# Gate and up as seven block products in a hybrid decoder step on one Trainium2 core

### What does this kernel compute?

```python
z = x @ w_in                                    # retention heads and sliding-window heads
h = layer_norm(ALPHA * x + mixed @ w_out)
f = (silu(h @ w_ffn_gate) * (h @ w_ffn_up)) @ w_ffn_down
y = layer_norm(ALPHA * h + f)
```

### Which lines change?

Each weight matrix is cut into 2048 x 256 units, 22 of gate and 22 of up, which alternate. A unit is a 2 x 2 block of weights (two halves of the input features, two blocks of 128 hidden features), multiplied with the 2 x 2 blocks of h (two halves of the features, two halves of the tokens) as seven products instead of eight. A product is 8 blocks x 3 matmuls of 288 columns. Four sums of weight blocks are formed by VectorE in each unit; the seven combinations of h are formed and split once, into 14 operand buffers. Sums of products that belong together are added in one PSUM bank; ScalarE copies part sums of the bank out before the next product is added, and VectorE forms the four output blocks from these and the other banks. A ring of three slots of 128 x 1024 holds the split weights; the first six products all use slot 0.

h goes to DRAM and comes back for the down stage; f goes to DRAM pair by pair. The down product is a stage of its own behind all gate and up units, with h rows and f groups loaded again. In the layer norm GpSimd subtracts the mean in 6 of the 16 rows, VectorE in the others, and no matmul follows the rows one by one. 1 MB weight transfers replace those of 256 KB in gate and up. Each `...` is a part left out.

```diff
-LN_PIECES = (8, 10, 12, 14)
+HK = KT // 2
+PAIRS = HT // 2
+LAP = 3
+PROD = 7
+RING = 3
+DOWN_LOOPS = 4
+POOL_ROWS = 6
...
+        unit_raw = [at("unit_raw0", [P, 2, HK, 2 * P], W_OFF),
+                    at("unit_raw1", [P, 2, HK, 2 * P], 4 * OPB)]
...
+        h_dram = nc.dram_tensor("h_dram", (D, TL), F32).ap()
+        f_dram = nc.dram_tensor("f_dram", (FFN, TL), F32).ap()
...
+        def lap_unit(i, n, par):
+            return i * (2 * LAP) + (2 * (n + 1) + par)
...
+        def ring_slot(q):
+            return 0 if q < 6 else q % RING
...
+            def unit(m, par):
+                src = (w_gate, w_up)[par]
+                for kh in range(2):
+                    sp_.dma_start(unit_raw[par][:, kh], src[kh * (D // 2):(kh + 1) * (D // 2), bass.ds(m * (2 * P), 2 * P)]
+                                  .rearrange("(k p) n -> p k n", p=P)).then_inc(unit_in[par], 16)
...
+            sp_.wait_ge(piece_used, B_FFN * 4)
+            unit(0, 0)
+            for r in range(KT):
+                sp_.wait_ge(h_row, r + 1)
+                sp_.dma_start(h_dram[r * P:(r + 1) * P, :], yb[:, r, :]).then_inc(h_kept[r // HK], 16)
+            sp_.wait_ge(op_lo, 5)
+            unit(0, 1)
+            with sp_.Fori(0, LAPS) as i:
+                for n in range(LAP):
+                    for par in range(2):
+                        sp_.wait_ge(unit_lo, lap_unit(i, n, par) * PROD - PROD)
+                        unit(i * LAP + (n + 1), par)
+            sp_.wait_ge(unit_lo, S_LAST)
+            for rb_ in range(DN):
+                down(B_FFN + rb_, 0, rb_)
+            with sp_.Fori(1, GROUPS) as g:
+                with sp_.Fori(0, DN) as rb_:
+                    down(g * DN + (rb_ + B_FFN), g, rb_)
...
-            def ffn_tile(b, par, use):
-                for q in range(SLOTS):
-                    pe.wait_ge(piece_lo, b * 4 + (q + 5))
-                    if q == 0:
-                        pe.wait_ge(g_free[par], use)
-                    for n in range(2):
-                        for k in range(KP):
-                            kk = KP * q + k
-                            for w, x, one in ((wh, hh, kk == 0), (wh, hl, False), (wl, hh, False)):
-                                mm = pe.matmul(G[:, par, n, 0:NL], w[:, q, k, :], x[:, kk, n * NL:(n + 1) * NL],
-                                               start=one, stop=(kk == KT - 1 and w is wl))
-                    mm.then_inc(piece_used, 1)
...
-            def gate_up(b0, u0, m0=0):
-                with pe.Fori(m0, KP) as m:
-                    ffn_tile(m * 2 + b0, 0, m + u0)
-                    ffn_tile(m * 2 + (b0 + 1), 1, m + u0)
-            def downs(b0, u0, gs, fl_count):
-                wait_apart(pe, f_lo, fl_count)
+            def product(u, par, j, slot, first=False):
+                pe.wait_ge(unit_lo, u * PROD + (j + 1))
+                if first:
+                    pe.wait_ge(op_lo, (1, 4, 4, 4, 5, 6, 7)[j])
+                if j == 0 and not first:
+                    pe.wait_ge(block_done, u * 4 - 4)
+                elif j == 2:
+                    pe.wait_ge(part_kept, u * 3 + 1)
+                elif j == 4:
+                    pe.wait_ge(part_kept, u * 3 + 2)
+                elif j == 6:
+                    pe.wait_ge(block_done, u * 4 + 1)
+                bank = (G[:, 0, 0, 0:NL], G[:, 0, 1, 0:NL], G[:, 1, 0, 0:NL], G[:, 1, 1, 0:NL]) if par == 0 else \
+                    tuple(A[:, i, 0:NL] for i in range(4))
+                out = bank[(0, 1, 0, 2, 0, 3, 1)[j]]
+                one = j in (0, 1, 3, 5)
+                xh_, xl_ = ops_hl[j]
+                for k in range(HK):
+                    for n, (w, x) in enumerate(((uh, xh_), (uh, xl_), (ul, xh_))):
+                        mm = pe.matmul(out, w[slot][:, k, :], x[:, k, :], start=(one and k == 0 and n == 0),
+                                       stop=(k == HK - 1 and n == 2), skip_group_check=True)
+                mm.then_inc(product_done, 1)
+            for par in range(2):
+                for j in range(PROD):
+                    product(par, par, j, ring_slot(par * PROD + j), first=(par == 0))
+            with pe.Fori(0, LAPS) as i:
+                for n in range(LAP):
+                    for par in range(2):
+                        for j in range(PROD):
+                            product(lap_unit(i, n, par), par, j, ((2 * (n + 1) + par) * PROD + j) % RING)
+            def downs(g, gs):
+                wait_apart(pe, f_lo, g * KP + KP)
                 with pe.Fori(0, DN) as r:
-                    down(r + b0, gs, r * 2 + u0)
...
+                    down(g * DN + (r + B_FFN), gs, (g * DN + r) * 2 + U_FFN)
+            pe.wait_ge(block_done, 4 * (UNITS - 1))
+            pe.wait_ge(f_lo, KP)
+            for r in range(DN):
+                down(B_FFN + r, 0, U_FFN + 2 * r)
+            with pe.Fori(0, DOWN_LOOPS) as i:
+                downs(i * 2 + 1, 1)
+                downs(i * 2 + 2, 0)
...
+            def operand_hi(j, src, neg=False):
+                if neg:
+                    act.activation(ops_hl[j][0][:, :, :], src, ACT.Identity, scale=-1.0).then_inc(op_hi, 1)
+                else:
+                    act.copy(ops_hl[j][0][:, :, :], src).then_inc(op_hi, 1)
+            def weight_hi(u, par, j, slot, sets=None):
+                raw_ = unit_raw[par]
+                if j == 0:
+                    act.wait_ge(unit_in[par], sets)
+                if j in (1, 2, 3, 4):
+                    act.wait_ge(w_sum, u * 4 + (0, 2, 3, 4, 4)[j])
+                src = (raw_[:, 0, :, 0:P], raw_[:, 0, :, P:2 * P], t2[:, :, :], t2[:, :, :], t1[:, :, :],
+                       raw_[:, 1, :, 0:P], raw_[:, 1, :, P:2 * P])[j]
+                act.copy(uh[slot][:, :, :], src).then_inc(unit_hi, 1)
+            def keep_part(par, part):
+                bank = G[:, 0, 0, 0:NL] if par == 0 else A[:, 0, 0:NL]
+                c_ = (cg, cu)[par]
+                dst = (c_[:, 0, t_a], c_[:, 1, t_a], c_[:, 0, t_b])[part]
+                act.copy(dst, bank).then_inc(part_kept, 1)
+            def unit(u, par, m, slots, last_par, before=None):
+                for j in range(PROD):
+                    if before is None:
+                        act.wait_ge(product_done, u * PROD + (j - 2))
+                    else:
+                        before(j)
+                    if j == 0 and last_par is not None:
+                        keep_part(last_par, 2)
+                    elif j == 3:
+                        if par == 0:
+                            act.wait_ge(f_ready, m)
+                        else:
+                            act.wait_ge(f_out, m * 16)
+                        keep_part(par, 0)
+                    elif j == 5:
+                        keep_part(par, 1)
+                    weight_hi(u, par, j, slots[j], m * 32 + 32)
+                    if j == 3 and par == 1:
+                        act.wait_ge(block_done, u * 4)
+                        act.activation(cg[:, :, :], cg[:, :, :], ACT.Silu).then_inc(gate_act, 1)
             for r in range(KT):
                 act.wait_ge(normed, r + 1)
...
+                act.activation(yb[:, r, :], ln_t[:, r % 2, :], ACT.Identity,
+                               bias=vec[:, 3, r:r + 1], scale=vec[:, 2, r:r + 1]).then_inc(h_row, 1)
+                if r == HK:
+                    act.wait_ge(h_row, HK)
+                    operand_hi(0, yb[:, k1, t_a], neg=True)
+            act.wait_ge(h_row, KT)
+            weight_hi(0, 0, 0, 0, 32)
+            operand_hi(3, yb[:, k2_, t_b])
+            act.wait_ge(op_sum, 2)
+            operand_hi(2, yb[:, k2_, t_b])
+            act.wait_ge(op_sum, 3)
+            operand_hi(1, yb[:, k1, t_a])
+            act.wait_ge(product_done, 1)
+            weight_hi(0, 0, 1, 0)
+            operand_hi(4, yb[:, k1, t_b])
+            keep_part(0, 0)
+            act.wait_ge(product_done, 2)
+            weight_hi(0, 0, 2, 0)
+            operand_hi(5, yb[:, k2_, t_a])
+            act.wait_ge(product_done, 3)
+            keep_part(0, 1)
+            weight_hi(0, 0, 3, 0)
+            act.wait_ge(op_sum, 4)
+            operand_hi(6, yb[:, k2_, t_a])
+            for j in (4, 5, 6):
+                act.wait_ge(product_done, j)
+                weight_hi(0, 0, j, 0)
+            act.wait_ge(op_lo, 7)
+            unit(1, 1, 0, [ring_slot(PROD + j) for j in range(PROD)], 0)
...
+            def operand_lo(j, src, count, neg=False):
+                dve.wait_ge(op_hi, count)
+                h_, l_ = ops_hl[j]
+                if neg:
+                    dve.scalar_tensor_tensor(out=l_[:, :, :], in0=src, scalar=-1.0, in1=f32(h_[:, :, :]), op0=ALU.mult,
+                                             op1=ALU.subtract).then_inc(op_lo, 1)
+                else:
+                    dve.tensor_tensor(l_[:, :, :], src, f32(h_[:, :, :]), ALU.subtract).then_inc(op_lo, 1)
+            def operand_sum(out, a, b, count):
```

(174 more changed lines are left out.)

280 lines of the change are left out of this document (119 added, 161 removed).

### What does the profiler show before the change?

How to read it: one execution, slowest core, us unless ns; L and a number is a source line. 1 busy time by engine, 2 the same in 40 slices (tenths; PEclk the granted TensorE clock), 3 DMA queues, 4 the chain that set the end, 5 groups by cost and what they waited for, 6 DMA issues and landing times.

```text
span 2809.6 us, 51897 instructions
## 1 busy us (share of the span) xinstructions
PE 2692.9 (96%) x19793; PEld 2607.4 (93%) x19793; DVE 1125.7 (40%) x1885; ACT 745.6 (27%) x1388; POOL 364.5 (13%) x319
## 2 busy tenths in 40 slices
PE   6999999999999987999999999999999999999993
PEld 5989898988779987999999999999999999999993
DVE  6344343435665447223232333323232323333346
ACT  4222232324442225222222222222222222222223
POOL 4102021213430477000000000000000000000002
PEclk9999999999999998999999999999999999999997
DMA  5223232331222221222222222222222222222231
GB/s 162 85 77 113 81 106 86 104 100 52 63 61 71 71 75 49 83 82 82 83 82 82 82 83 83 83 80 86 82 82 81 84 82 82 82 83 83 83 110 68
DMA packets 411227, 235.23 MB, mean 84 GB/s; under 512 B 14848, under 2 KB 404432, under 8 KB 409696
## 3 DMA queue, kind: packets, MB, share of 16 engines
q1 hardware_dynamic: 401936, 204.00, 25.1%
q0 software_dynamic: 8512, 25.08, 2.8%
q10 hardware_dynamic: 688, 4.85, 0.5%
HBM read 218.99 MB, written 15.34 MB: 83 GB/s over the span
## 4 chain that ended last, share of the span: by engine, by line
PE 90%; DVE 6%; ACT 2%; POOL 1%; issue 1%; DMA 0%; ACTq 0%; DVEq 0%; POOLq 0%
PE G L567 39%; PE G L578 20%; PE G L552 18%; PE G L592 7%; PE A L698 1%; ACT lg L1145 1%; DVE ln_t L1672 1%; DVE hl L1668 1%; PE A L656 1%; DVE yo L1752 1%; PE A L652 1%; PE A L685 1%; POOL xl L1767 0%; PE A L748 0%; PE A L805 0%
## 5 line engine op out<-in xcount | busy, mean ns | idle before, releaser
L1334 DVE TENSOR_TENSOR wl<-raw,wh 128x512 fp32r<-128x512 f32 x728 | 529.9, 729 | 1167.8 <-ACT wh L1006 1167.5
L1006 ACT CAST wh<-raw 128x512 fp32r<-128x512 f32 x760 | 470.0, 619 | 1486.8 <-PE G L567 587.0
L567 PE MATMUL G<-hh,wl 128*128 128x288 f32 x2752 | 812.2, 295 | 0.0
L567 PE MATMUL G<-hl,wh 128*128 128x288 f32 x2752 | 810.3, 294 | 0.0
L567 PE MATMUL G<-hh,wh 128*128 128x288 f32 x2752 | 809.3, 294 | 0.0
L567 PEld LDWEIGHTS G<-hh,wl 128*128 128x128 f32 x2752 | 516.2, 188 | 0.0
L567 PEld LDWEIGHTS G<-hh,wh 128*128 128x128 f32 x2752 | 516.2, 188 | 0.0
L567 PEld LDWEIGHTS G<-hl,wh 128*128 128x128 f32 x2752 | 516.2, 188 | 0.0
L578 PE MATMUL G<-fh,wl 128*128 128x288 f32 x1408 | 415.5, 295 | 0.0
L578 PE MATMUL G<-fh,wh 128*128 128x288 f32 x1408 | 414.7, 295 | 0.0
L578 PE MATMUL G<-fl,wh 128*128 128x288 f32 x1408 | 414.6, 294 | 0.0
(11 more groups left out here) (250 smaller groups left out, 2311.3 us busy)
## 6 DMA issues: line engine op xcount, KB each, us to landing
raw<-in_w_ffn_gate SPq DMA_DIRECT2D x176, 256.0 KB, 2.9
raw<-in_w_ffn_up SPq DMA_DIRECT2D x176, 256.0 KB, 2.9
raw<-in_w_ffn_down SPq DMA_DIRECT2D x176, 256.0 KB, 2.8
raw<-in_w_in SPq DMA_DIRECT2D x168, 256.0 KB, 2.9
raw<-in_w_out SPq DMA_DIRECT2D x64, 256.0 KB, 2.8
states<-in_state_ret POOLq DMA_DIRECT2D x32, 256.0 KB, 4.6
out_ret_s<-states POOLq DMA_DIRECT2D x32, 256.0 KB, 2.6
xin<-in_x_prompt ACTq DMA_DIRECT2D x4, 1024.0 KB, 8.6
```

Of the source, the lines that this page charges most:

```text
L567: mm = pe.matmul(G[:, par, n, 0:NL], w[:, q, k, :], x[:, kk, n * NL:(n + 1) * NL], start=one, stop=(kk == KT - 1 and w is wl))
L1006: act.copy(wh[:, q], raw[:, q]).then_inc(piece_hi, 1)
L1334: dve.tensor_tensor(wl[:, q], raw[:, q], f32(wh[:, q]), ALU.subtract).then_inc(piece_lo, 1)
```

### How long did it take before?

| | before |
|---|---|
| median of three runs | 2808.64 us (2807.75 to 2810.43) |
| span of the profiled execution | 2809.6 us |
| TensorE busy, share of the span | 96%, 19793 matmuls |
| VectorE busy | 40% |
| ScalarE busy | 27% |
| GpSimd busy | 13% |
| chain that ended last: TensorE, VectorE, ScalarE | 90%, 6%, 2% |
| read from and written to HBM | 218.99 MB, 15.34 MB; 83 GB/s over the span |

### Did it help?

The edit cost 1.1% of the run time.

The changed kernel takes 2841.18 us (median of 4 runs, 2837.32 to 2848.03) against 2809.53 us (2807.75 to 2810.69) before: ratio 1.0112, 95% interval 1.0094 to 1.013. The forecast was 2772 us with a range of 2742 to 2812 us.

What follows compares the result with a forecast made beforehand. The prediction took TensorE to bound the kernel where the change acts. It summed 2809 - 139 + 55 + 42 + 3 = 2770 us, stated as 2772 us, range 2742 to 2812 us.

Steps and rivals of the forecast that it cites:

- matmuls saved: Gate and up: matmuls fall from 8448 to 7392; 1056 x 0.132 = 139 us come off TensorE's path.
- stalls in the units: Gate and up: VectorE and ScalarE chains make products wait, 2.5 us lost per pair of units, 55 us over 22 pairs.
- the start: Around the layer norm: operand sums and splits in series with ScalarE, and one shared weight slot, cost about 42 us more.
- turn to the down stage: Between gate and up and the down stage: costs some 3 us; the 4224 down matmuls stay.
- That the path in gate and up holds nothing but matmuls and the waits of one product for another: Steady gate and up: TensorE-bound, 757 matmuls in 100 us without gap; only the 55 us of chain stalls are added.
- the other chain, to product 6: Within a unit: product 6 waits for bank copy, cast, remainder and block sum after product 4, about 3.4 us.
- the forecast's chain of sums and splits over 2304 columns: At the start: operands come from sums and splits at about 2.5 us each, in series with ScalarE.
- The strongest way to the other side: Gate and up: semaphore hops and register waits stretch both unit chains, 5 to 6 us lost per pair, about 2835 us; slower 0.13.

### Why was the prediction wrong?

The forecast was 2772 us, from 2809 - 139 (matmuls saved) + 55 (stalls in the units) + 42 (the start) + 3 (turn to the down stage). The kernel takes 2841 us. **The main cause: two waits of TensorE that the sum did not hold, at the jump back of its loop over three pairs of units and at each group of the down stage, cost 53 and 38 us by the trace, with the slower clock behind them. Each was taken away alone: with TensorE's loop written out as straight code the kernel took 2805.8 us, with the f split of the down stage moved ahead of the last piece 2800.2 us.**

- *That 1056 matmuls at 0.132 us come off the path, 139 us.* Right. They are gone, and with every stall outside the start removed the kernel took 2721.3 us.
- *That the path in gate and up holds nothing but matmuls and the waits of one product for another.* This step failed. The loop of TensorE had become 1008 matmuls long. At each of six jumps back its code was loaded again, 6.2 to 7.2 us in which it did nothing (40 us), and behind each gap it ran at half clock for a while (13 us more). Straight code for TensorE alone took 41 us off gate and up, where six shorter stalls that the gaps had hidden came up again; with those stalls gone in both kernels, the loop cost 49 us over straight code; the same done to the other three engines' loops took nothing off. In the kernel before, a long loop in place of the short ones cost 7 us over four jumps. The gap is as large as it is because of where the loop starts: 64 idle waits ahead of it, which moved it by 32 instructions, brought the six gaps to 2.8 to 3.3 us and the kernel to 2815.6 us.
- *That some 2.5 us per pair are lost to the chains of VectorE and ScalarE, 55 us.* The mechanism was right, the size too large. The f product and the bank copy do make product 2 of a gate unit late, by 1.36 us (1.7 forecast), and for the other chain, to product 6, the trace shows no wait. About 20 us of it were to be had: with the product f made in two halves and the weight sums put ahead of it the kernel took 2825.1 us. Halves alone gave nothing (2840.9 us), since the next cast was then late by nearly as much.
- *That the start costs 42 us more.* Near: it is 50. TensorE loses 83 us between the column sums and the steady work, where it lost 33. Its first wait, 33 us, is for the layer norm rows, which no matmul follows any more; the second, 19 us, is the forecast's chain of sums and splits over 2304 columns in series with ScalarE; and 16 us come in five shorter waits before the next products. Another order of the same steps saved 7 us in that stretch.
- *That the turn to the down stage costs 3 us and the 4224 down matmuls stay as they were.* This step failed too. The turn itself takes 0.1 us and the matmuls are the same, but the split of the next group's last f row had been put behind the fourth weight piece on ScalarE and VectorE, and that piece's cast waits for the last matmul of the group. So each of ten groups began 2.4 to 2.9 us late, and the clock fell behind some of them: 604.7 us in place of 566.8 us.
- *The strongest way to the other side: 5 to 6 us lost per pair, time 2835 us.* The time came out there, but not by that way. What was lost per pair is 1.4 us inside the units and, over 21 pairs, 2.5 us more as a share of the 53 us of the jumps and the clock behind them; the 38 us of the down stage have nothing to do with the pairs.

What stays open: why a pair of units takes 45.2 us with no stall in it, where 336 matmuls at the pace of before take 44.5 us (0.4 us are two steps of 0.24 and 0.21 us at the head of each unit, the rest is 0.1333 us from matmul to matmul instead of 0.1325); how short a loop must be to stay loaded (one of some 1,920 instructions was still loaded again, the one of the kernel before, some 1,200, was not); and how much of the remaining 43 us at the start the single weight slot holds, which was not tried (ScalarE waits 16.5 us there for a product to free it).

### What carries over to other kernels?

When a change makes an engine's loop body long, look at the body's length before anything else: a loop that was free can cost microseconds at every jump, and straight code, which here was loaded ahead while it ran, had no gap. Put the step that the last matmul of a stage waits behind before the step that waits for that matmul. In a chain of two engines, the step that feeds the other engine goes first and one's own side work after it: the same steps in another order gave 16 us, where making one of them shorter gave nothing.

### What did the runs show of the hardware that was not expected?

- A wait at a jump can carry a wrong name. The six gaps were put down to a VectorE step or to "issue", and stayed when VectorE's loop was gone.
- Moving TensorE's loop by 32 instructions, with no work changed, took 25.6 us off (2841.2 to 2815.6 us).
- A stall costs more than its length. In the changed kernel a gap of 6 to 7 us was followed by matmuls 0.24 us apart instead of 0.13. This window begins in one of the gaps and reaches past it, with the granted clock 0.50 in the seventh column of figures:

```profile
1313.60:1320.40 6.80, 4.58 (x19) 4.58 (x20) 3.69 (x4) 0.00 (x0) 0.73 (x1) 0.50 0.22 85
```

  That is the 1.2 GHz level of the clock. The Trainium skill ("TensorE: Matmul & The Clock Gate", Part 1: The HAM clock gate) states the two levels, 1.2 and 2.4 GHz, and that an idle engine falls to the lower; the trace agrees. The gaps of 1.6 to 2.0 us in the kernel before with the long loop were followed by no such stretch.
- The same stalls of 2.9 us in the down stage lowered the clock more or less often: that stage took 604.7 us in one profiled execution and 611.9 to 614.9 us in seven others whose down stage was the same. So a gain of a few us in one stage (7 us at the start) can be lost in another that no one changed, until the stalls there are gone.
